# A convolutional decoder layer on eight cores: other tile lengths, one product a block in the last tile, two gates ahead in the first, a head without fillers between columns

## The chip, the cores and the metric

The program runs on all 8 cores of one Trainium2 chip. Each core computes one sequence of the batch, all with the same program, and nothing is exchanged. The metric is the device time of the slowest core in microseconds (us); the median of a few runs counts.

## The reference

A macaron block on x of 8 x 4096 x 1024 (float32), D_FF = 2816:

```python
h = x + 0.5 * swiglu(rmsnorm(x), ffn1)
z = rmsnorm(h) @ w_in          # 7 parts of 1024: a_val, a_gate, B, C, x, g_a, g_b
a = causal_dwconv31(a_val * sigmoid(a_gate)) + bias
y_a = silu(layernorm(a)) @ a_w_out
y_b = (B * causal_dwconv3(C * x)) @ b_w_out
h = h + (sigmoid(g_a) * y_a + sigmoid(g_b) * y_b) @ w_o
h = h + 0.5 * swiglu(rmsnorm(h), ffn2)
out = rmsnorm(h)
```

## The kernel before

**Tiles and layout.** Channels lie on the 128 partitions in 8 chunks (KC), tokens along the free dimension. A core's 4096 tokens are cut into five tiles, TL = 576, 960, 960, 960, 640. Every projection of a tile is made of *blocks*: a block is 128 output channels over all tokens of the tile, and it accumulates over k, 8 steps (11 for the down projections, whose 22 chunks are taken in two halves). Tokens of a tile go as two halves, h = 0 and 1, each into one bank of 512 float32 columns of a pair (ps0 to ps3 are four such pairs): each step of k is two products, with the same weights and half the tokens each. All of these are line 1068. Weights come from HBM as slabs (float32 there, bfloat16 on chip) into a ring of 8 slots; POOL issues the load of a slab (L1563) when the last block that used the slot's old slab is done, seven slabs ahead. A slab of 2048 columns holds two blocks of 8 steps.

**Stages of a tile**, by the names of the events: gate/up/down of FFN1; M norm (sq, sum, hi, lo, st, ln, ex), um (the normed input); branch A: ag, av (GLU), tha and glu, ci and 30 taps of the convolution per chunk on VectorE (L1441), lsum/lsq, the layer norm (mean, m2, var, ln, ex, nmr, lmul L1486, ladd L1493), aact on ScalarE (L1248); branch B: bx, bc, bb with cx, v0, v1, v2 (L1511), bact; gb and ob (t2, L1527), ga and oa (thc, t1 L1534, mm L1540), wo (hw, L1547), W norm, uf, FFN2, Y norm, fin, store. Before h is updated by wo it is read back from HBM (hld, L1607), where hst had put it after FFN1, since t2 uses its place.

**Order.** The program is unrolled. A planner (class Order) simulates the engines with a cost for each event and writes the order of TensorE, VectorE, ScalarE and SP; at run time each engine goes through its list strictly in that order and waits for semaphores. Units of FFN go (tile, which): (0,1) (1,1) (0,2) (2,1) (1,2) (3,1) (2,2) (4,1) (3,2) (4,2), with the mixer of tile m ahead of (m,2). TensorE's blocks are in two lists: *main*, and *side*, which holds the pairs ag, av. Side pairs of tile m+1 are let in by side_on (L282) from the end of wo of tile m, those of tile 0 at once; at most three convolutions are open (NAB), since each has a buffer. So tile 0's A branch runs on VectorE beside FFN1 of tile 1 and branch B of tile 0, and must be done when oa(0,0) comes. In the main list the gates of B run two ahead of ob (GB_LEAD), while each ga stands with its oa.

**Head and end.** x of tile 0 comes in four pieces (L1577), slab 0 and 1 in halves (L1556, L1557); the first gate and up blocks are computed together, column by column (L972), on x times the gain, as the norm's factor is put in afterwards (gs). Products on constants (L956, 512 columns) keep TensorE busy: 8 at the start, 4 behind the first piece, one after each of six columns. Then the sums of the squares (L1003) go to free quarters of banks. The last down half of tile 4 runs in two parts of tokens (ENDS, dh, L1031), each with its own sums (yst), ln and ex, two yf on VectorE (L1388) and two stores (L1589).

Of the kernel before, what the change touches and what calls it, by code (L numbers as in the profile page):

```python
# [9 lines left out]
AF = mybir.ActivationFunctionType  # L10
# [3 lines left out]
KC = 8  # L14
SEQ = 4096
TL = [576, 960, 960, 960, 640]
# [27 lines left out]
GB_LEAD = 2  # L44
NTH = 3
# [28 lines left out]
ENDS = [(0, 400), (400, 240)]  # L74

END_DIRECT = (2, KC)

# [77 lines left out]
class Order:  # L155
# [126 lines left out]
    def side_on(self, ev):  # L282
        return ev[1] == 0 or ("wo", ev[1] - 1, KC - 1) in self.end
# [54 lines left out]
def pe_ns(n, t):  # L338

    return n * (TL[t] / 2 / 2.4 + 2.5) * 1e-3  # L340
# [91 lines left out]
def make_order():  # L432
# [82 lines left out]
    def last_part():  # L515
        q, t = LQ, LT
        o.add("act", ("yld", 0), 1.5, [("silu", q, FC - 1)])
        for h, (_, n) in enumerate(ENDS):
# [23 lines left out]
            for c in range(2):  # L542
                o.add("dve", ("yf", c, h), 0.1 + 4 * us, [("yex", h)] + [("yg", k, h) for k in range(4 * c, 4 * c + 4)], 3)
                o.add("sp", ("yo", c, h), 3.3, [("yf", c, h)])
# [45 lines left out]
    def mixer_rest(m):  # L590
# [174 lines left out]
def build():  # L765
# [32 lines left out]
    with ExitStack() as st:  # L798
# [60 lines left out]
        def ps3(ev):  # L859
            n = TL[tile_of(ev)] // 2  # L860
            return in_slot(ev)[:].rearrange("p (h n) -> p h n", h=2)[:, :, 0:n]

        def two(ap):
            return ap.rearrange("p (h n) -> p h n", h=2)
# [88 lines left out]
        def tensor_program(pe):  # L953
# [8 lines left out]
            assert pe_seq[:2] == [("gate", 0, 0), ("up", 0, 0)]  # L962
# [15 lines left out]
            for ev in pe_seq[2:]:  # L978
                kind, t = ev[0], tile_of(ev)
                n, g = TL[t] // 2, group.get(ev, 0)  # L980
# [3 lines left out]
                if kind == "yst":  # L984
                    h = ev[1]
                    n = ENDS[h][1]
                    parts = []
                    if END_DIRECT[h] < KC:
                        pe.wait_ge(*done("ylo", h))
                        pe.wait_ge(*done("yhi", h))  # L990
                        parts = [fs_hi(("yhi", h), n), fs_lo(("yhi", h), n)]
                    for part in parts:
                        pe.matmul(ps[:, 0:n], lhsT=ones[:], rhs=part, start=(part is parts[0]), stop=False)
# [5 lines left out]
                if ev == ("st", "x", 0):  # L999
                    for k in range(KC):  # L1000
                        pe.wait_ge(*done("sq", "x", 0, k))
                        for i in range(4):
                            last = pe.matmul(first_sums(i), lhsT=ones[:], rhs=first_square(k)[:, i * TL[0] // 4:(i + 1) * TL[0] // 4],  # L1003
                                             start=(k == 0), stop=(k == KC - 1))
                    last.then_inc(s_step["st"], 1)
                    continue
                if kind == "st":
                    pe.wait_ge(*done("lo", *ev[1:]))
                    pe.wait_ge(*done("hi", *ev[1:]))
                    parts = [fs_hi(("hi",) + ev[1:], TL[t]), fs_lo(("hi",) + ev[1:], TL[t])]  # L1010
                    for k in range(KC - DIRECT.get(ev[1:], 0), KC):
                        pe.wait_ge(*done("sq", ev[1], t, k))
                        parts.append(fs_hi(("sq", ev[1], t, k), TL[t]))
                    for h in range(2):
                        for i, part in enumerate(parts):
                            last = pe.matmul(ps[:, h * BANK:h * BANK + n], lhsT=ones[:], rhs=part[:, h * n:(h + 1) * n],  # L1016
                                             start=(i == 0), stop=(i == len(parts) - 1))
# [18 lines left out]
                for k in range(nk):  # L1036
# [30 lines left out]
                    for h in range(2):  # L1067
# [4 lines left out]
        def scalar_program(act):  # L1072
# [4 lines left out]
            for ev in act_seq:  # L1077
# [97 lines left out]
                elif kind == "ln":  # L1175
                    _, n, t = ev
                    if n == "x" and t == 0:
                        act.wait_ge(*done("st", n, t))
                        for i in range(2):
                            src = psum[i][:].rearrange("p (h n) -> p h n", h=2)[:, :, TL[0] // 2:3 * TL[0] // 4]  # L1180
                            half_rs = rs[RS_OF[n, t]][:, i * TL[0] // 2:(i + 1) * TL[0] // 2]
                            last = act.activation(out=two(half_rs), in_=src, func=AF.Ln, bias=EPS, scale=1.0)
# [101 lines left out]
        def vector_program(dve):  # L1284
# [4 lines left out]
            for ev in dve_seq:  # L1289
# [275 lines left out]
        def sync_program(sp):  # L1565
            for ev in sp_seq:
# [16 lines left out]
                elif kind == "yo":  # L1583
# [30 lines left out]
            sp.wait_ge(s_end, 16 * 2 * len(ENDS))  # L1614
# [28 lines left out]
```

## Time and profile before

| | us |
|---|---|
| median of 3 runs (2997.44 to 2999.6) | 2997.96 |
| the profiled execution | 3012.69 |
| its span, slowest core (7), granted clock 0.994 | 3011.1 |
| spans of cores 0 to 3 | 2993.9 to 2995.9 |
| spans of cores 4 to 7, clock 0.992 to 0.994 | 3006.4 to 3011.1 |

PE is TensorE's products, PEld its weight loads, DVE VectorE, ACT ScalarE, SP the queue of plain transfers, POOL that of the weights. A timeline row gives a start, a length, and how many instructions of a kind follow one another (x16). A product's length reaches past the start of the next, so the spacing of starts is its cost. A row of a stretch gives its length, busy time of each engine, TensorE's granted clock (1.00 is 2.4 GHz), the share of the 16 DMA engines and GB/s. "Landing" is the time from issue to the last byte's arrival.

### The profile page before, as it was taken

The numbers are of one execution on the slowest core, as the hardware profiler recorded it, in microseconds if no ns is written. First come the engines' busy times: TensorE is split into PE (matmuls) and PEld (weight loads), VectorE is DVE, ScalarE is ACT, GpSimd is POOL, SyncE is SP. The second block draws the span as 40 slices with busy tenths as digits, with TensorE's granted clock in tenths as the row PEclk, the third lists the DMA queues.
The fourth block names the chain that finished last, engine by engine and source line by source line (L and its number), as shares of the span: only waits on it lengthen the run. The fifth ranks groups of instructions, "written<-read, shape, count | busy, mean of one in ns | idle before, by whom it ended". The sixth has DMA issues, their size and how long they took to land.

```text
span 3011.1 us, 47553 instructions; the slowest of 8 cores (2993.9 to 3011.1 us)
## 1 busy us (share of the span) xinstructions
PE 2988.5 (99%) x17154; PEld 1682.8 (56%) x17154; DVE 2391.3 (79%) x2477; ACT 791.6 (26%) x1035; POOL 318.4 (11%) x606
## 2 busy tenths in 40 slices
PE   8999999999999999999999999999999999999998
PEld 6755567775444444444444444445664454557676
DVE  4479996899999538999987337999998259999553
ACT  2221233322113314112123214212224141124313
POOL 1101011111001000000001000001111000011110
PEclk9999999999999999999999999999999999999999
DMA  9985499989546567547746566445975564549975
GB/s 176 175 176 97 74 171 165 195 131 196 90 66 134 86 142 145 85 72 154 148 77 133 89 124 145 83 82 104 196 138 94 101 124 70 103 74 166 167 113 99
DMA packets 110883, 373.14 MB, mean 124 GB/s; under 512 B 11968, under 2 KB 14144, under 8 KB 110656
## 3 DMA queue, kind: packets, MB, share of 16 engines
q0 software_dynamic: 86688, 277.91, 57.4%
q1 hardware_dynamic: 23680, 92.02, 9.7%
q8 instruction: 144, 2.36, 0.3%
q14 instruction: 83, 0.68, 0.1%
q10 hardware_dynamic: 288, 0.17, 0.0%
HBM read 614.37 MB, written 33.55 MB: 215 GB/s over the span
## 4 chain that ended last, share of the span: by engine, by line
PE 98%; DMA 1%; DVE 0%; issue 0%; ACT 0%; DVEq 0%; POOL 0%; ACTq 0%; SPq 0%; POOLq 0%
PE ps L1068 96%; PE ps L1031 1%; PE ps L1016 1%; DMA hT<-h 1%; DMA wslot<-wpack 0%; PE ps L972 0%; PE ps L1003 0%; DVEq L798 0%; PE ps L956 0%; DVE acc L1540 0%; DVE region L1534 0%; DVE hT L1547 0%; ACT fs L1160 0%; DVE uT L1425 0%; DVE region L1316 0%
## 5 line engine op out<-in xcount | busy, mean ns | idle before, releaser
L1068 PE MATMUL ps<-uT,wslot 128*128 128x480 bf16 (+2 forms) x11104 | 1964.1, 339 | 0.4 <-DVE uT L1425 0.4
L1068 PEld LDWEIGHTS ps<-uT,wslot 128*128 128x128 bf16 x11104 | 1089.6, 98 | 857.2 <-issue 0.8
L1441 DVE SCALAR_TENSOR_TENSOR acc<-abuf,vecs_sb,acc 128x960 f32<-128x960 f32 (+2 forms) x1200 | 1219.9, 1062 | 15.0 <-ACT acc L1227 2.7
L1068 PE MATMUL ps<-region,wslot 128*128 128x480 bf16 (+2 forms) x4016 | 716.5, 340 | 0.0
L1563 POOL DMA_DIRECT2D wslot<-wpack x598 | 315.8, 528 | 2645.3 <-PE ps L1068 2616.0
L1068 PEld LDWEIGHTS ps<-region,wslot 128*128 128x128 bf16 x4016 | 394.7, 98 | 312.5
L1091 ACT ACTIVATE ff<-ps 128x960 f32<-128x960 f32 (+2 forms) x197 | 171.7, 872 | 823.7 <-PE ps L1068 823.2
L1324 DVE TENSOR_TENSOR region<-ff,ps 128x960 bf16<-128x960 f32 (+2 forms) x219 | 218.7, 999 | 95.9 <-PE ps L1068 92.4
L1068 PE MATMUL ps<-acc,wslot 128*128 128x480 bf16 (+2 forms) x1632 | 278.2, 330 | 0.7 <-DVE acc L1540 0.4
L1068 PEld LDWEIGHTS ps<-acc,wslot 128*128 128x128 bf16 x1632 | 159.7, 98 | 112.4 <-issue 2.6
L1340 DVE SCALAR_TENSOR_TENSOR hT<-ps,hT 128x960 f32<-128x960 f32 (+2 forms) x136 | 141.3, 1039 | 12.6 <-PE ps L1068 12.5
L1282 ACT ACTIVATE region<-ps 128x960 f32<-128x960 f32 (+2 forms) x80 | 68.1, 852 | 316.1 <-PE ps L1068 316.0
L1534 DVE SCALAR_TENSOR_TENSOR region<-region,ps 128x960 f32<-128x960 f32 (+2 forms) x40 | 40.3, 1007 | 139.1 <-PE ps L1068 139.1
L1160 ACT ACTIVATE fs<-hT 128x960 f32<-128x960 f32 (+5 forms) x98 | 87.7, 895 | 225.2 <-DVE hT L1340 186.3
L1527 DVE SCALAR_TENSOR_TENSOR hT<-region,ps 128x960 f32<-128x960 f32 (+2 forms) x40 | 40.2, 1005 | 128.0 <-PE ps L1068 128.0
L1395 DVE TENSOR_TENSOR rs<-rs,fs 128x960 f32<-128x960 f32 (+2 forms) x116 | 119.6, 1031 | 24.6 <-ACT fs L1160 24.4
L1511 DVE SCALAR_TENSOR_TENSOR ff<-region,vecs_sb,ff 128x960 f32<-128x960 f32 (+2 forms) x80 | 85.1, 1064 | 12.2 <-ACT ff L1273 11.9
L1425 DVE SCALAR_TENSOR_TENSOR uT<-hT,vecs_sb,rs 128x960 bf16<-128x960 f32 (+2 forms) x88 | 87.8, 1040 | 7.3 <-ACT rs L1196 7.3
L1240 ACT ACTIVATE fs<-acc 128x960 f32<-128x960 f32 (+2 forms) x35 | 31.0, 885 | 184.9 <-DVE acc L1441 184.9
L1547 DVE SCALAR_TENSOR_TENSOR hT<-ps,hT 128x960 f32<-128x960 f32 (+2 forms) x40 | 40.4, 1009 | 33.4 <-PE ps L1068 30.8
L1204 ACT ACTIVATE abuf<-ps 128x960 f32<-128x960 f32 (+2 forms) x40 | 34.1, 853 | 98.9 <-PE ps L1068 87.6
L1501 DVE TENSOR_TENSOR region<-ff,ps 128x960 f32<-128x960 f32 (+2 forms) x40 | 40.1, 1001 | 24.4 <-PE ps L1068 24.2
(94 smaller groups left out, 984.8 us busy)
## 6 DMA issues: line engine op xcount, KB each, us to landing
wslot<-wpack POOLq DMA_DIRECT2D x398, 512.0 KB, 5.9
wslot<-wpack POOLq DMA_DIRECT2D x160, 352.0 KB, 4.3
region<-xT SPq DMA_DIRECT2D x32, 480.0 KB, 7.0
hT<-xT SPq DMA_DIRECT2D x12, 960.0 KB, 21.2
h<-hT SPq DMA_DIRECT2D x12, 960.0 KB, 10.2
hT<-h SPq DMA_DIRECT2D x12, 960.0 KB, 6.5
outT<-hT SPq DMA_DIRECT2D x12, 960.0 KB, 12.7
wslot<-wpack POOLq DMA_DIRECT2D x44, 256.0 KB, 5.9
```

The lines of the kernel that those rows point to most:

```text
L1068: last = pe.matmul(ps[:, h * BANK:h * BANK + n], lhsT=lhs, rhs=rhs[:, h * n:(h + 1) * n], start=(k == 0), stop=(k == nk - 1))
L1091: act.activation(out=two(ff_at(ev, TL[t])), in_=ps3(("gate", q, f)), func=AF.Silu).then_inc(mine, 1)
L1160: act.activation(out=dst, in_=src, func=AF.Square).then_inc(mine, 1)
L1282: act.activation(out=two(th_at(m, i, part)), in_=ps3(src), func=AF.Tanh, scale=0.5).then_inc(mine, 1)
L1324: dve.tensor_tensor(out=two(a_f(f, t)), in0=two(gated), in1=ps3(("up", q, f)), op=ALU.mult).then_inc(mine, 1)
L1340: dve.scalar_tensor_tensor(out=h, in0=new, scalar=0.5, in1=h, op0=ALU.mult, op1=ALU.add).then_inc(mine, 1)
L1395: dve.tensor_tensor(out=r, in0=r, in1=fs_at(("sq", n, t, k), TL[t]), op=ALU.add).then_inc(mine, 1)
L1425: dve.scalar_tensor_tensor(out=dst, in0=src, scalar=vcol(g + k), in1=rs[RS_OF[n, t]][:, 0:TL[t]], op0=ALU.mult, op1=ALU.mult).then_inc(min ...
L1441: dve.scalar_tensor_tensor(out=a, in0=ab_at(m, j, k, TL[m]), scalar=vcol(V_ADW + j * CA + k), in1=a, op0=ALU.mult, op1=ALU.add).then_inc(m ...
L1511: dve.scalar_tensor_tensor(out=v, in0=cx_at(m, j, k, TL[m]), scalar=vcol(V_BCW + j * CB + k), in1=v, op0=ALU.mult, op1=ALU.add).then_inc(m ...
L1547: dve.scalar_tensor_tensor(out=h, in0=ps3(("wo", m, i)), scalar=0.5, in1=h, op0=ALU.mult, op1=ALU.add).then_inc(mine, 1)
L1563: pool.dma_start(out=wslot[n % NW][:, 0:ne], in_=w_d[:, a:a + ne]).then_inc(s_w[n % NW], 16)
```

## The change

Tiles become 704, 960, 960, 960, 512. A tile of at most 512 tokens takes one product per step of k, in one bank (parts). In tile 0 two blocks ga go ahead of oa (GA_LEAD). The first pair ag, av of tile 1 may run before wo of tile 0 is done (side_on), and a pair that runs so early is never forced (ahead). The six products on constants between the first columns go; 8 and 5 are added behind the second and third piece of x. The sums of squares of tile 0 move into the first blocks, before their last two columns, and use both banks of ps3, so that up(0,1) waits for their logarithm. The last tile's parts are 304 and 208 tokens; the second is stored in four pieces (END_BATCH). The planner counts 7.3 us for reading h back in tile 0.

```diff
-TL = [576, 960, 960, 960, 640]
+TL = [704, 960, 960, 960, 512]
+GA_LEAD = (2, 0, 0, 0, 0)
-ENDS = [(0, 400), (400, 240)]
+ENDS = [(0, 304), (304, 208)]
+END_BATCH = (4, 2)
+def parts(n):
+    return 1 if n <= BANK else 2
...
-                if pool is self.side and s <= now + 0.01 and self.side_due(pool[i][0]):
+                if pool is self.side and s <= now + 0.01 and self.side_due(pool[i][0]) and not self.ahead(pool[i][0]):
...
     def side_on(self, ev):
-        return ev[1] == 0 or ("wo", ev[1] - 1, KC - 1) in self.end
+        return ev[1] == 0 or ev[2] < 1 and ev[1] == 1 or ("wo", ev[1] - 1, KC - 1) in self.end
+    def ahead(self, ev):
+        return ev[1] and ("wo", ev[1] - 1, KC - 1) not in self.end
...
-            o.main.append([("ga", m, i), ("oa", m, i)])
+        o.main += [[("ga", m, i)] for i in range(GA_LEAD[m])]
+        o.main += [[("ga", m, i + GA_LEAD[m]), ("oa", m, i)] for i in range(KC - GA_LEAD[m])]
+        o.main += [[("oa", m, i)] for i in range(KC - GA_LEAD[m], KC)]
         for c in range(4):
-            o.add("sp", ("hld", m, c), 3.3, [("mm", m, 2 * c + 1)])
+            o.add("sp", ("hld", m, c), 3.3 if m else 7.3, [("mm", m, 2 * c + 1)])
...
+            def first_sums_of_squares(n):
+                for k in range(KC):
+                    pe.wait_ge(*done("sq", "x", 0, k))
+                    for h in range(2):
+                        last = pe.matmul(psum[3][:, h * BANK:h * BANK + n], lhsT=ones[:], rhs=first_square(k)[:, h * n:(h + 1) * n],
+                                         start=(k == 0), stop=(k == KC - 1))
+                last.then_inc(s_step["st"], 1)
...
-            pe.wait_ge(*landed("hx", 0, 0))
-            warm(4)
+            for c, n in enumerate((4, 8, 5)):
+                pe.wait_ge(*landed("hx", 0, c))
+                warm(n)
...
-                if k < KC - 2:
-                    warm(1)
+                if k == KC - 3:
+                    first_sums_of_squares(n)
...
+                if ev == ("up", 0, 1):
+                    pe.wait_ge(*done("ln", "x", 0))
...
-                    for h in range(2):
+                    for h in range(nh):
                         last = pe.matmul(ps[:, h * BANK:h * BANK + n], lhsT=lhs, rhs=rhs[:, h * n:(h + 1) * n],
```

## Rows read from the trace of the kernel before

**Rows 1.** The page's busy times
```profile
PE 2988.5 (99%) x17154; PEld 1682.8 (56%) x17154; DVE 2391.3 (79%) x2477; ACT 791.6 (26%) x1035; POOL 318.4 (11%) x606
```

**Rows 2.** Waits of TensorE behind the head: us in total, times, longest
```profile
PE ps L1016 <- ACT fs L1160: 1.4, 2, 1.2
```

**Rows 3.** Timeline of TensorE: start us, us, engine, line, operation
```profile
1024.86 3.40 PE L1068 MATMUL ps<-uT,wslot 128*128 128x480 bf16 x16
1028.10 3.40 PE L1068 MATMUL ps<-region,wslot 128*128 128x480 bf16 x16
...
2821.85 2.34 PE L1068 MATMUL ps<-acc,wslot 128*128 128x320 bf16 x16
...
2824.02 2.34 PE L1068 MATMUL ps<-uT,wslot 128*128 128x320 bf16 x16
```

**Rows 4.** Groups of TensorE by form, tile 4's: count | busy us, mean ns | idle
```profile
L1068 PE MATMUL ps<-uT,wslot 128*128 128x320 bf16 x1952 | 270.6, 300 | 0.0
...
L1068 PE MATMUL ps<-region,wslot 128*128 128x320 bf16 x656 | 92.5, 303 | 0.0
...
L1068 PE MATMUL ps<-acc,wslot 128*128 128x320 bf16 x608 | 85.3, 301 | 0.4 <-ACT acc L1099 0.3 <-DVE acc L1540 0.2
```

**Rows 5.** Timeline of the head; a stretch (last columns: clock, DMA share, GB/s)
```profile
17.38 1.12 PE L972 MATMUL ps<-uT,wslot 128*128 128x288 bf16 x4 [7.01 <-DMA wslot<-wpack]
...
20.80 0.38 PE L956 MATMUL ps<-region,ones 128*128 128x512 bf16 x1
...
21.02 0.65 PE L972 MATMUL ps<-uT,wslot 128*128 128x288 bf16 x4
...
26.11 19.10 PE L1068 MATMUL ps<-uT,wslot 128*128 128x288 bf16 x147
...
12.00:14.00 2.00, 0.00 (x0) 0.00 (x0) 0.34 (x1) 0.56 (x1) 0.00 (x0) 1.00 0.99 249
```

**Rows 6.** Timeline at the first product of oa(0,0)
```profile
482.12 0.87 ACT L1248 ACTIVATE acc<-fs,vecs_sb 128x576 bf16<-128x576 f32 x1 [0.38 <-DVE fs L1493]
482.25 2.54 PE L1068 MATMUL ps<-acc,wslot 128*128 128x288 bf16 x16
```

**Rows 7.** VectorE in tile 0's A branch: stretch, groups, timeline
```profile
184.70:482.10 297.40, 297.40 (x1819) 177.89 (x1817) 288.98 (x374) 79.47 (x123) 34.56 (x66) 1.00 0.69 122
...
L1441 DVE SCALAR_TENSOR_TENSOR acc<-abuf,vecs_sb,acc 128x576 f32<-128x576 f32 x240 | 182.2, 808 | 4.1 <-ACT acc L1227 1.3
...
168.91 5.92 DVE L1425 SCALAR_TENSOR_TENSOR uT<-hT,vecs_sb,rs 128x576 bf16<-128x576 f32 x8
...
421.24 2.34 DVE L1425 SCALAR_TENSOR_TENSOR uT<-hT,vecs_sb,rs 128x960 bf16<-128x960 f32 x2
```

**Rows 8.** Loads of h for tile 0 (L1607, 480 to 540 us)
```profile
DMA to landing us min/median/max: 14.0/14.8/15.4
```

**Rows 9.** Stretches at 960, 576 tokens; slabs landing (L1563, 2750:2775); plain transfers
```profile
200.00:240.00 40.00, 40.00 (x212) 20.56 (x211) 39.58 (x52) 6.84 (x10) 3.69 (x7) 1.00 0.50 80
60.00:100.00 40.00, 40.00 (x329) 31.96 (x327) 19.55 (x26) 5.21 (x7) 6.34 (x12) 1.00 1.04 182
...
DMA to landing us min/median/max: 11.9/15.9/17.2
...
q1 hardware_dynamic: 23680, 92.02, 9.7%
```

**Rows 10.** Timeline of tile 3: last aact, and ob
```profile
2304.83 2.27 ACT L1248 ACTIVATE acc<-fs,vecs_sb 128x960 bf16<-128x960 f32 x2 [0.57 <-DVE fs L1493]
...
2341.63 3.40 PE L1068 MATMUL ps<-region,wslot 128*128 128x480 bf16 x16
```

**Rows 11.** The tail: last product; issues of the last stores, us to landing
```profile
3003.46 0.26 PE L996 MATMUL ps<-fs,ones 128*128 128x240 bf16 x1 [0.80 <-ACT fs L1111]
...
outT<-hT SPq DMA_DIRECT2D x2, 800.0 KB, 4.4
...
outT<-hT SPq DMA_DIRECT2D x2, 480.0 KB, 3.2
```

More of the change, by code:

```diff
@@ L338, in pe_ns @@
 def pe_ns(n, t):
-    return n * (TL[t] / 2 / 2.4 + 2.5) * 1e-3
+    return n / 2 * (TL[t] / 2.4 + 2.5 * parts(TL[t])) * 1e-3
 def act_us(t, extra=0.0):
@@ L541, in last_part @@
             o.add("act", ("yex", h), 0.1 + 0.8 * us, [("yln", h)])
-            for c in range(2):
-                o.add("dve", ("yf", c, h), 0.1 + 4 * us, [("yex", h)] + [("yg", k, h) for k in range(4 * c, 4 * c + 4)], 3)
+            w = END_BATCH[h]
+            for c in range(KC // w):
+                o.add("dve", ("yf", c, h), 0.1 + w * us, [("yex", h)] + [("yg", k, h) for k in range(w * c, w * c + w)], 3)
                 o.add("sp", ("yo", c, h), 3.3, [("yf", c, h)])
@@ L859, in ps3 @@
         def ps3(ev):
-            n = TL[tile_of(ev)] // 2
-            return in_slot(ev)[:].rearrange("p (h n) -> p h n", h=2)[:, :, 0:n]
+            h = parts(TL[tile_of(ev)])
+            return in_slot(ev)[:, 0:h * BANK].rearrange("p (h n) -> p h n", h=h)[:, :, 0:TL[tile_of(ev)] // h]
         def two(ap):
-            return ap.rearrange("p (h n) -> p h n", h=2)
+            return ap.rearrange("p (h n) -> p h n", h=parts(ap.shape[-1]))
         def a_f(f, t):
@@ L975, in tensor_program @@
                         last.then_inc(s_step[ev[0]], 1)
-                if k < KC - 2:
-                    warm(1)
-            for ev in pe_seq[2:]:
+                if k == KC - 3:
+                    first_sums_of_squares(n)
+            for ev in pe_seq[3:]:
                 kind, t = ev[0], tile_of(ev)
-                n, g = TL[t] // 2, group.get(ev, 0)
+                nh = parts(TL[t])
+                n, g = TL[t] // nh, group.get(ev, 0)
                 ps = psum[g % 4]
@@ L986, in tensor_program @@
                     n = ENDS[h][1]
-                    parts = []
+                    terms = []
                     if END_DIRECT[h] < KC:
@@ L990, in tensor_program @@
                         pe.wait_ge(*done("yhi", h))
-                        parts = [fs_hi(("yhi", h), n), fs_lo(("yhi", h), n)]
-                    for part in parts:
-                        pe.matmul(ps[:, 0:n], lhsT=ones[:], rhs=part, start=(part is parts[0]), stop=False)
+                        terms = [fs_hi(("yhi", h), n), fs_lo(("yhi", h), n)]
+                    for part in terms:
+                        pe.matmul(ps[:, 0:n], lhsT=ones[:], rhs=part, start=(part is terms[0]), stop=False)
                     for k in range(KC - END_DIRECT[h], KC):
@@ L998, in tensor_program @@
                     continue
[L999 to L1006, printed above, removed]
                 if kind == "st":
@@ L1009, in tensor_program @@
                     pe.wait_ge(*done("hi", *ev[1:]))
-                    parts = [fs_hi(("hi",) + ev[1:], TL[t]), fs_lo(("hi",) + ev[1:], TL[t])]
+                    terms = [fs_hi(("hi",) + ev[1:], TL[t]), fs_lo(("hi",) + ev[1:], TL[t])]
                     for k in range(KC - DIRECT.get(ev[1:], 0), KC):
                         pe.wait_ge(*done("sq", ev[1], t, k))
-                        parts.append(fs_hi(("sq", ev[1], t, k), TL[t]))
-                    for h in range(2):
-                        for i, part in enumerate(parts):
+                        terms.append(fs_hi(("sq", ev[1], t, k), TL[t]))
+                    for h in range(nh):
+                        for i, part in enumerate(terms):
                             last = pe.matmul(ps[:, h * BANK:h * BANK + n], lhsT=ones[:], rhs=part[:, h * n:(h + 1) * n],
-                                             start=(i == 0), stop=(i == len(parts) - 1))
+                                             start=(i == 0), stop=(i == len(terms) - 1))
                     last.then_inc(s_step["st"], 1)
@@ L1066, in tensor_program @@
                     lhs = w[:, (b0 + k) * 128:(b0 + k + 1) * 128]
-                    for h in range(2):
+                    for h in range(nh):
                         last = pe.matmul(ps[:, h * BANK:h * BANK + n], lhsT=lhs, rhs=rhs[:, h * n:(h + 1) * n],
@@ L1178, in scalar_program @@
                         act.wait_ge(*done("st", n, t))
[L1179 to L1182, printed above, removed]
+                        last = act.activation(out=two(rs[RS_OF[n, t]][:, 0:TL[t]]), in_=first_sums(), func=AF.Ln, bias=EPS, scale=1.0)
                         last.then_inc(mine, 1)
@@ L1382, in vector_program @@
                     dve.wait_ge(*done("yex", h))
-                    for k in range(4 * c, 4 * c + 4):
+                    b, n = ENDS[h]
+                    nk = END_BATCH[h]
+                    for k in range(nk * c, nk * c + nk):
                         dve.wait_ge(*done("yg", k, h))
-                    b, n = ENDS[h]
-                    a = hT[:, 4 * c:4 * c + 4, b:b + n]
-                    spread = end_part(rs[RS_OF["Y", LT]], h).unsqueeze(1).to_broadcast([128, 4, n])
+                    a = hT[:, nk * c:nk * c + nk, b:b + n]
+                    spread = end_part(rs[RS_OF["Y", LT]], h).unsqueeze(1).to_broadcast([128, nk, n])
                     dve.tensor_tensor(out=a, in0=a, in1=spread, op=ALU.mult).then_inc(mine, 1)
@@ L1613, in sync_program @@
                 sp.wait_ge(s_out[c], 16 * (NT - 1))
-            sp.wait_ge(s_end, 16 * 2 * len(ENDS))
+            sp.wait_ge(s_end, 16 * sum(KC // w for w in END_BATCH))
         block = st.enter_context(nc.Block())
```

14 lines of the change are left out of this document (7 added, 7 removed).

## The prediction

> **What bounds the kernel now.** I read the page first: TensorE is busy 99% of the span [rows 1]. Then its waits: behind the head the longest is 1.2 us [rows 2], so in the middle it waits for almost nothing. The time is thus the number of products times their spacing, plus a head and a tail. The spacing comes from starts of equal blocks of 16 products [rows 3]: 3.24 us for 480 columns and 2.17 for 320, so 202.5 and 135.6 ns, each its columns at 2.4 GHz plus about 2.5 ns; 288 columns are then 122.5 and 352 are 149.2. VectorE, 79% busy on the page, has stretches without a gap, of which one decides below.
>
> The sum is against the profiled execution, 3012.7 us (span 3011.1). That is 14.7 over the median of 2998.0: its die ran at clock 0.992 to 0.994, while cores 0 to 3 had spans of 2994 to 2996. A difference of a few us carries over one to one.
>
> **Fewer products.** The columns stay 4096 in all, so their own time doesn't change. Tile 4 has 1952 + 656 + 608 = 3216 products at L1068 [rows 4]. One per block leaves 1608, and 1608 fewer at 2.5 ns is 4.0 us. The dummies of 512 columns start their successor 0.22 us later [rows 5], so a full bank goes at the same rate. -4.0.
> The Trainium skill says otherwise (TensorE: Matmul & The Clock Gate, Back-to-back issue gap): in a stream with weight loads a product of 512 takes about 131 ns, less than its columns' time. As an estimate by that page of the skill, 1608 products would save 136 us more. The trace disagrees, with 0.22 us for 512 columns and 202.5 ns for 480.
>
> **The head.** Before, the first product starts at 17.38, and the third group of products at 26.11 [rows 5]. Useful in between are 32 products at 122.5 ns, 3.9 us, so the head costs 22.2 us, with the squares' sums (2.2) and six dummies in it. The first columns come 0.28 us apart per product at first and 0.16 later, that is, at 1.2 GHz after 7 us of idling: the 3.3 us to 20.7 cost 1.65. After, tile 0's x is 0.52 MB larger; at 249 GB/s [rows 5] the slab and x land 2.1 us later, at 19.5. The sums are 16 products of 352, 2.4 us, and wait for nothing: the last square is 2 x 0.76 us after the last piece of x, the sums start 3.6 after the first product. The dummies between columns (1.3 to 1.7 us) are gone; the 13 behind pieces 1 and 2 keep TensorE active for most of the time before, so I take 0.5 us at half clock. 19.5 + 0.5 + 2.4 = 22.4. +0.2, between -1.5 and +2. Up(0,1) now needs the bank pair of the sums and waits for their logarithm; 2 columns and a gate group (3.6 us) cover its 1.2.
>
> **Tile 0's A branch.** This is the large term. oa(0,0) needs all eight aact. The last of these starts at 482.12 and ends at 482.99; oa(0,0) starts at 482.25 and reaches its eighth k 1.7 us later [rows 6]. The slack is about 0.8 us. From the first glu (184.7) on, VectorE has no gap to give: 289.0 busy of 297.4, some 4 of the rest being the dependent chain of the layer norm [rows 7]. It issues 324 operations of tile 0's width there: 240 taps [rows 7], 16 of v1 and v2, 8 each of glu, cx, bact, t2, lmul and ladd, 14 sums and 6 of the norm. A back-to-back operation of 576 takes 0.73 us ((5.92 - 0.81)/7) and of 960 1.13 (2.34 - 1.21) [rows 7], so 128 tokens more cost 0.133 us each, together 43.1. ScalarE's steps at the end add 0.7.
> TensorE runs 55 blocks of tile 0 from there to oa(0,0) (14 of ag and av, 24 of B, 16 of gb and ob, one ga); each grows by 16 x 26.7 ns, together 23.5, and 0.2 for sums. Two more ga give 4.8. That leaves 43.8 - 28.5 - 0.8 = 14.5 us. The only other block let through is tile 1's first ag and av (side_on): 6.5 us at 960 columns, and its glu adds 1.1 to VectorE before the end. 14.5 - 6.5 + 1.1 = 9.1; VectorE waited about 0.8 us for TensorE's ob there, which goes. **A stall of 8.3 us** that no row of before shows. Its bounds: 3, if the pair's glu falls behind the end and the norm chain's 4 us of gaps fill, and 10, if no gap goes and ScalarE sets the pace of the last eight (about 0.87 us a step against 0.80). Everything behind oa(0,0) waits in order: wo, the FFN of tile 0, its stores; nothing later gives it back, as TensorE bounds there. After 7.0 idle us the rows show 1.65 us lost at 1.2 GHz; I add 1.6 (0 to 1.7).
>
> **h back and the norm after wo.** Tile 0's four loads of h took 14.0 to 15.4 us [rows 8], and TensorE's 1.2 us at the sums of W [rows 2] are what came of it. Wo is then 8 x 2.39 = 19.1 us instead of 15.7, and slabs are asked for less often, so that wait goes. With (1,0) spent earlier, four side blocks (13 us) and the sums (1.2) still cover ln, ex and eight uf, up to about 0.5. -0.8, between -1.4 and +1.
>
> **Transfers in tile 4.** A slab of 2048 columns costs 0.50 x 6.48 = 3.24 us of all 16 engines (at 960 tokens the share is 0.50 [rows 9]). Tile 4 asked for one in 4.35 us and will in 3.45: 94% of the engines. Tile 0 before ran with one in 3.92 and x for tile 1 beside it at 1.04, with no wait [rows 9]. But POOL asks seven slabs ahead: in B, where half are half slabs, that is 22.8 us before and 18.1 after, and under the stores of tile 3 (3.9 MB, at 292 us for 92 MB of plain transfers 12.5 us of the engines) slabs took up to 17.2 to land [rows 9]. The queue now drains at 6% and not 25%. Loads of h(4) may take the 14.8 of tile 0 [rows 8]; wo covers 13.8. Between 0 and 6; most of this lies just inside the lead. +1.0.
>
> **Covered at nothing.** In tile 3 FFN1 of tile 4 shrinks by 29 us of cover, VectorE's by 10; its last aact ends at 2307.1, while ob still runs at 2341.6 [rows 10]. Tile 4's own A branch gains slack (VectorE 43 less, TensorE 57 blocks x 0.45 = 26 less). Planned times (hld at 7.3) move no work. Without that cover each us missing would be a stall at oa(3,0).
>
> **The tail.** From the last product, 3003.46, to the end are 7.6 us [rows 11]. 208 columns for 240 make five steps 0.03 shorter, four yf of 416 take 2.0 for 2.2, and the last store has 208 KB instead of 480; 800 took 4.4 and 480 took 3.2 [rows 11], 0.37 per 100 KB, so 1.0 less, halved for two more issues behind each other. -0.8, between -1.5 and +0.5.
>
> Sum: -4.0 + 0.2 + 8.3 + 1.6 - 0.8 + 1.0 - 0.8 = +5.5. 3012.7 becomes 3018.2, and the median 2998.0 becomes **3003.5**.
>
> **Rivals.** The forecast (stall 3 to 10): chance 0.52.
> *The branch is covered.* The order that the planner writes has cover I don't see, or VectorE starts earlier: ag(0,0) went at a boundary 6.5 us after one that it just missed. Then 8.3 + 1.6 go: 2993.6, faster. For it: every wait in the middle is short now, which only a balanced order gives. Against: um(0) ends 1.1 us later, not earlier, and each of the 324 operations must come before. It decides once 10 us of cover are found. 0.28.
> *Transfers bound tile 4.* Tile 4's mixer needs 40 slabs, 130 us, and stores and h, 19, in 138; less seven slabs ahead. If the queue falls behind at the stores and again at h, some 6 us join: 3009.5, slower. For it: 17.2 us of landing at 75% load. Against: tile 0's FFN. It decides when landing passes 18.1. 0.15.
> *It isn't what it says*: products of 512 come no cheaper per block, by two weight loads or a bank shared with its reader; the 4.0 is lost: 3007.5. 0.04.
> *Consecutive products overlap within their columns*, so that a block costs less with one: 2867 by the figure of the Trainium skill above. The rows exclude it. 0.01.
>
> **How the numbers follow.** A measurement tells 0.2%, 6.0 us, from no change. The forecast spreads about +5.5 by 4 on either side: 0.02 faster, 0.26 same, 0.24 slower. Covered: 0.14 faster, 0.14 same. Transfers: 0.03 same, 0.12 slower. The last two: 0.01 faster, 0.02 same, 0.02 slower. Faster 0.17, same 0.45, slower 0.38. The range goes from 2990.5, 3 us under the covered case for its head and tail, to 3010.5, a us over the transfers; the outer parts of both and the last rival leave 0.18 out. The likeliest case alone: 2999 to 3009.
>
> **What would show it.** A wait of TensorE at L1068 for ScalarE's acc L1248 (or VectorE's fs L1493), of 8 us, near 546 us (482.25, 28 for FFN1 of tile 0, 35 for what follows it), with blocks of 480 columns right before it; VectorE's share 97% or more from tile 0's first tap on. Products of 512 start 215.8 ns apart. First product near 19.5. Slabs in tile 4 land in over 15 us. I am wrong if that wait is under 3 us, if TensorE waits for wslot in tile 4 by more than 3, or if the head moves by more than 2.

## The result, and the profile after it

The changed kernel takes 3022.5 us (median; 3020.7 to 3023.1 where nothing disturbed it) against 2997.9 for the kernel before on the same chip: a ratio of 1.0081, 95% interval 1.0070 to 1.0091. It is slower by 24.6 us. The forecast was 3003.5, with a range up to 3010.5.

In some executions, and in most of those of e2 to e6, a few cores ran at a lower granted clock and ended later; so beside the ratio, and in e2 to e6 in its place, I use the mean span of the cores with a granted clock of 0.994 or more. This mean moves by 0.3 to 4 us from one execution of a kernel to another, so that differences of under a microsecond say little. Its median over the executions is 2994.6 for the kernel before and 3017.9 for the changed one: +23.3 us.

The page after, busy times:

```profile
PE 2980.6 (99%) x15525; PEld 1517.8 (50%) x15525; DVE 2392.5 (79%) x2479; ACT 791.2 (26%) x1036; POOL 318.7 (11%) x606
```

The share of TensorE is still 99% as in [rows 1], and 1629 products are gone. The page doesn't show a loss of 25 us. TensorE's waits do (us in total, times, longest), all of the slowest core:

```profile
PE ps L1086 <- DMA wslot<-wpack: 6.5, 3, 2.5
PE ps L970 <- DMA hT<-xT: 5.2, 3, 4.4
PE ps L1086 <- ACT acc L1117: 5.2, 2, 4.1
PE ps L1086 <- DVE hT L1355: 4.9, 2, 3.6
PE ps L1086 <- DVE uT L1441: 3.1, 4, 1.5
PE ps L1086 <- DVE region L1339: 2.5, 3, 1.9
PE ps L1086 <- ACT acc L1263: 2.2, 4, 1.0
```

L1086 was L1068 before, where no wait of TensorE behind the head was longer than the 1.2 us at the sums, L1016 [rows 2]. L970 is the head. The others stand in five places. The first is the one that I forecast, oa(0,0), in TensorE's timeline:

```profile
541.65 0.46 PE L1086 MATMUL ps<-acc,wslot 128*128 128x352 bf16 x2
543.07 0.46 PE L1086 MATMUL ps<-acc,wslot 128*128 128x352 bf16 x2 [0.96 <-ACT acc L1263]
543.93 0.46 PE L1086 MATMUL ps<-acc,wslot 128*128 128x352 bf16 x2 [0.41 <-ACT acc L1263]
...
545.67 3.34 PE L1086 MATMUL ps<-acc,wslot 128*128 128x352 bf16 x8 [0.41 <-ACT acc L1263]
548.80 1.08 PE L1086 MATMUL ps<-uT,wslot 128*128 128x352 bf16 x3
```

Before, this block ran in one piece [rows 6]. Now each pair of products waits for its aact. The eight from 545.67 take 3.13 us up to the next block, where 8 x 149 ns would be 1.2: at 1.2 GHz they need 293 ns each, 2.3, and short waits between them are the rest. From the first glu of tile 0 to this block (us, then each engine's busy time) VectorE has hardly a gap:

```profile
203.00:541.00 338.00, 338.00 (x1912) 186.86 (x1910) 329.09 (x370) 83.81 (x122) 35.38 (x67) 1.00 0.69 114
```

329.1 of 338.0 busy, 97%, as in [rows 7] with 289.0 of 297.4. The second place is behind wo(0), at the sums and the eight uf of W; the other three lie in tile 4, the first of them in its FFN1:

```profile
602.76 1.35 PE L1032 MATMUL ps<-fs,ones 128*128 128x352 bf16 x8 [0.83 <-ACT fs L1178]
...
617.74 22.54 PE L1086 MATMUL ps<-uT,wslot 128*128 128x352 bf16 x150 [1.47 <-DVE uT L1441]
...
2250.31 3.61 PE L1086 MATMUL ps<-uT,wslot 128*128 128x512 bf16 x16 [1.35 <-DVE hT L1355]
2257.49 5.34 PE L1086 MATMUL ps<-uT,wslot 128*128 128x512 bf16 x24 [3.56 <-DVE hT L1355]
```

In FFN1 TensorE waits for the residuals (L1355). The other two are slabs in branch B, and the products that need the last h behind wo(4):

```profile
2820.68 1.89 PE L1086 MATMUL ps<-uT,wslot 128*128 128x512 bf16 x8 [1.83 <-DMA wslot<-wpack]
2826.46 1.89 PE L1086 MATMUL ps<-uT,wslot 128*128 128x512 bf16 x8 [2.16 <-DMA wslot<-wpack]
2832.55 3.47 PE L1086 MATMUL ps<-uT,wslot 128*128 128x512 bf16 x8 [2.48 <-DMA wslot<-wpack]
...
2877.54 13.77 PE L1086 MATMUL ps<-acc,wslot 128*128 128x512 bf16 x63 [0.30 <-DVE acc L1556]
2895.42 0.59 PE L1086 MATMUL ps<-acc,wslot 128*128 128x512 bf16 x1 [4.11 <-ACT acc L1117]
```

The last wait names ScalarE's pu (L1117, h times the gain for the first blocks of FFN2), but this stood on hw, and hw on the load of h. And L1355 was itself held by a transfer: the residual's line shows who made VectorE idle, and that TensorE then waited.

```profile
L1355 DVE SCALAR_TENSOR_TENSOR hT<-ps,hT x9: 672/683/693, 2236.4 to 2299.2; 128x512 f32<-128x512 f32 x9
its engine sat idle before it (us, times) until:
  DMA hT<-xT: 8.7, 3
who waited for it (us, times):
  ACT rs L1178: 7.9, 1
  PE ps L1086: 4.9, 2
```

Waits alone undercount, since some 3 to 10 us at 1.2 GHz follow many of the longer ones. So I take, of each kernel's profiled execution, the starts of all products, and call lost what is between two starts beyond the first one's columns at 2.4 GHz plus 2.5 ns. Mean over the undisturbed cores with all records (of before, cores 0 to 3), in us. "Work" is the sum of columns at 2.4 GHz plus 2.5 ns; "span" is the figure above, over all timed executions.

```
                  head  A(0)  W(0)  FFN1(4) uf(3)  B(4)  wo(4) other   work    span
before            13.7   0.4   0.7    0.0    0.6    1.1   0.0   1.2   2967.4  2994.6
after              9.9   6.2   3.0    7.5    2.1    5.3   8.7   1.1   2965.0  3017.9
e2 two products   10.1   6.5   3.4    7.1    2.0    4.8   7.9   1.0   2969.0  3020.4
e3 half slabs     10.4   6.1   3.0    0.0    2.1    0.2   1.2   1.1   2965.0  2998.0
e4 fewer taps     10.3   0.0   3.4    6.5    2.1    5.0   9.1   1.4   2965.0  3011.3
e5 no early pair  10.3  11.1   0.9    6.7    2.1    5.4   9.1   1.1   2965.0  3020.5
e6 no gates ahead 10.5  10.6   1.8    7.3    2.2    5.1   8.5   1.2   2965.0  3021.4
e7 no h back      10.4   6.2   3.9    6.8    2.1    4.8   1.3   1.2   2965.0  3010.8
e8 short store    10.1   6.0   3.1    0.0    2.1    5.5   8.6   1.0   2965.0  3010.6
e11 640 .. 576     9.9   0.3   5.9    3.1    1.1    2.1   2.3   1.3   2969.0  3005.0
e12 few dummies   13.5   0.0   0.0    0.0    0.6    1.1   0.0   1.4   2966.1  2991.9
e13 old lengths    9.1   0.0   0.0    0.0    0.6    1.1   0.0   1.4   2968.9  2990.0
```

After against before: lost +26.1, work -2.4, behind the last product -1.1: +22.6, and the spans of the same cores in the profiled executions differ by as much. Over all executions the spans say +23.3. Of it 20.4 us are three stages of tile 4.

### The profile page after: what moved, and what is told of

Read it like the earlier page. It is cut to its first block, busy times and chain, and to the rows that moved or that the text cites. A ratio compares the mean times of both kernels' runs of the same rounds, so it can differ in the third digit from the quotient of the medians.

```text
span 3021.1 us, 44307 instructions; the slowest of 8 cores (3015.1 to 3021.1 us)
## 1 busy us (share of the span) xinstructions
PE 2980.6 (99%) x15525; PEld 1517.8 (50%) x15525; DVE 2392.5 (79%) x2479; ACT 791.2 (26%) x1036; POOL 318.7 (11%) x606
## 4 chain that ended last, share of the span: by engine, by line
PE 92%; DMA 4%; DVE 2%; issue 1%; ACT 0%; DVEq 0%; SPq 0%; ACTq 0%; POOLq 0%
PE ps L1086 90%; DMA hT<-xT 1%; DMA hT<-h 1%; DVE acc L1457 1%; DMA wslot<-wpack 1%; PE ps L1032 1%; PE ps L1049 1%; DMA outT<-hT 1%; DVE uT L1441 0%; DVE acc L1502 0%; DVE hT L1441 0%; PE ps L995 0%; DVE region L1339 0%; ACT acc L1263 0%; DVE hT L1355 0%
## 5 line engine op out<-in xcount | busy, mean ns | idle before, releaser
L1086 PE MATMUL ps<-uT,wslot 128*128 128x480 bf16 (+2 forms) x10128 | 1965.1, 356 | 15.0 <-DMA wslot<-wpack 6.5
L1086 PEld LDWEIGHTS ps<-uT,wslot 128*128 128x128 bf16 x10128 | 990.9, 98 | 971.9 <-issue 22.5
L1086 PE MATMUL ps<-region,wslot 128*128 128x480 bf16 (+2 forms) x3688 | 716.1, 355 | 1.9 <-DVE region L1339 1.9
L1086 PEld LDWEIGHTS ps<-region,wslot 128*128 128x128 bf16 x3688 | 360.8, 98 | 348.2 <-issue 2.9
L1086 PE MATMUL ps<-acc,wslot 128*128 128x480 bf16 (+2 forms) x1328 | 269.9, 361 | 8.1 <-ACT acc L1117 5.2
L1339 DVE TENSOR_TENSOR region<-ff,ps 128x960 bf16<-128x960 f32 (+2 forms) x219 | 218.1, 996 | 70.8 <-PE ps L1086 67.4
L1086 PEld LDWEIGHTS ps<-acc,wslot 128*128 128x128 bf16 x1328 | 129.4, 98 | 142.3 <-issue 15.4
L1355 DVE SCALAR_TENSOR_TENSOR hT<-ps,hT 128x960 f32<-128x960 f32 (+2 forms) x136 | 142.1, 1045 | 20.9 <-PE ps L1086 12.0
L1441 DVE SCALAR_TENSOR_TENSOR uT<-hT,vecs_sb,rs 128x960 bf16<-128x960 f32 (+2 forms) x88 | 88.9, 1052 | 2.6 <-ACT rs L1211 2.5
L1563 DVE SCALAR_TENSOR_TENSOR hT<-ps,hT 128x960 f32<-128x960 f32 (+2 forms) x40 | 40.3, 1008 | 33.6 <-PE ps L1086 27.5
```

Of the source, the lines that this page charges most:

```text
L1086: last = pe.matmul(ps[:, h * BANK:h * BANK + n], lhsT=lhs, rhs=rhs[:, h * n:(h + 1) * n], start=(k == 0), stop=(k == nk - 1))
L1339: dve.tensor_tensor(out=two(a_f(f, t)), in0=two(gated), in1=ps3(("up", q, f)), op=ALU.mult).then_inc(mine, 1)
L1355: dve.scalar_tensor_tensor(out=h, in0=new, scalar=0.5, in1=h, op0=ALU.mult, op1=ALU.add).then_inc(mine, 1)
L1441: dve.scalar_tensor_tensor(out=dst, in0=src, scalar=vcol(g + k), in1=rs[RS_OF[n, t]][:, 0:TL[t]], op0=ALU.mult, op1=ALU.mult).then_inc(min ...
```

## The experiments

Each starts from the changed kernel (e12 from e13), and is read from the table's row and from its waits. In e3, e4, e7 and e8 the edit changes some of the results or leaves them out; their expectations say which.

**e1 and e13: the old lengths.**

```
-TL = [704, 960, 960, 960, 512]
+TL = [576, 960, 960, 960, 640]
-ENDS = [(0, 304), (304, 208)]
+ENDS = [(0, 400), (400, 240)]
```

> The changed kernel with the lengths of before put back (576, 960, 960, 960, 640 tokens, the end in parts of 400 and 240). The head without dummies, A's two gates ahead in tile 0, tile 1's first pair let through and the planned time of h's loads stay. My theory: all of the loss hangs on the lengths. Of the changed kernel's accounts only the shorter head (1.7 us) is left, and the stores of the tail in eight and two: 2994 to 2998, ratio to before 0.998 to 1.000. Rival: the early pair, the gates ahead or the head's new order cost by themselves what the changed kernel lost in the A branch and behind it (6.4 + 3): then 3003 to 3010. Every stall in tile 4 (23 us in all) should be gone by my theory.

> The kernel with the old lengths and all the rest of the change once more, in more rounds, since it is the fastest so far: 2992 to 2993, ratio to before 0.998 to 0.9985 where the runs are undisturbed. Rival: the 5 us were chance: ratio 0.9995 or more.

e1 gave a ratio of 1.0006 with a wide interval (0.9968 to 1.0044). e13, the same kernel in more executions, gave 2992.7 us, ratio 0.9983 (0.9973 to 0.9992), a little under the 2994 to 2998 first expected. Every stall in the middle is gone. With these lengths the early pair, the gates ahead and the head's order cost nothing; all of the loss hangs on the lengths. This version beats both kernels, by 5 us and 30.

**e2: two products a block in tile 4.**

```
 def parts(n):
-    return 1 if n <= BANK else 2
+    return 2
```

> The changed kernel with two products a block in tile 4 too (256 columns each instead of one of 512), everything else and the planned times as they are apart from the 2.5 ns of the second product. By the spacing that I used (columns at 2.4 GHz plus 2.5 ns) 1608 more products cost 4.0 us: 3026.5, ratio to the changed kernel 1.0013. Where TensorE waits for transfers in tile 4 the slower blocks are partly hidden: then 3024.5 to 3026. Rival: one product a block of a full bank saved nothing (the bank is held by both sides, or the load of weights is exposed): then 3022.5 or less.

Products of 256 columns start 109.2 ns apart, so two take 218.4 for the 215.8 of one of 512. By this the work grows by 4.0 us; the lost time falls by 1.0, and the mean span grows by 2.5, somewhat more than it moves by itself. The saving is thus of the forecast size in the spacing, and where tile 4 waits for transfers the faster products give some of it back.

**e3: half of each slab in tile 4.**

```
+                tile = UNITS[loads[n][1]][0] if key[0] in ("gu", "dn") else loads[n][1]
+                if tile == LT:
+                    ne //= 2
                 pool.dma_start(out=wslot[n % NW][:, 0:ne], in_=w_d[:, a:a + ne])
```

> The changed kernel with only the first half of each slab of weights of tile 4 loaded (the second half of each keeps what the slot held, so tile 4's numbers are other ones; every product and every other operation is as before). The theory: in tile 4 the transfers set the time, 19.5 us in three places (x(4) late in FFN1 by 7.5, slabs in B by 4.6 over before, h back and the blocks after wo by 7.4). With half of the slabs' bytes all three should go but for the part of x(4) that comes from its late issue: 3003 to 3008. Rival: the short stages have too little cover for the latency of a chain (store, load, residual, sums), and the bytes in flight don't matter: then only the waits for slabs go, 3016 to 3020.

The mean span falls from 3017.9 to 2998.0, and the three stages of tile 4 lose 1.4 us instead of 21.5, with every operation as before. TensorE's waits, core 0:

```profile
PE ps L970 <- DMA hT<-xT: 5.4, 2, 4.7
PE ps L1086 <- DVE uT L1441: 3.1, 4, 1.5
PE ps L1086 <- ACT acc L1263: 3.0, 6, 1.0
```

Neither slabs nor L1355 are left, and L1117 is down to 0.4. The windows over FFN1(4) and B(4) of tile 4 (last columns: clock, DMA share, GB/s), first of the changed kernel, then of e3, both core 0:

```profile
2240.00:2320.00 80.00, 75.41 (x339) 33.42 (x338) 74.06 (x82) 15.02 (x24) 12.72 (x24) 0.96 0.95 166
2780.00:2850.00 70.00, 67.07 (x304) 29.73 (x303) 40.41 (x56) 26.64 (x48) 11.66 (x22) 0.98 1.00 184
```

```profile
2240.00:2320.00 80.00, 80.00 (x376) 36.64 (x375) 79.79 (x87) 19.20 (x30) 13.25 (x25) 1.00 0.70 114
2780.00:2850.00 70.00, 70.00 (x327) 31.76 (x325) 37.59 (x52) 22.93 (x42) 12.19 (x23) 1.00 0.82 149
```

So the bytes in flight set these stages, and the rival of short cover falls as a cause by itself. That even x(4) came in time was more than I expected (3003 to 3008).

**e8 and e7: which transfer was late.** In e8 the store of tile 2's results is cut to 64 tokens; in e7 h(4) isn't loaded, and hw of tile 4 doesn't wait for it.

```
+                    if t == LT - 2:
...
+                        sp.dma_start(out=dst, in_=hT[:, 2 * c:2 * c + 2, 0:64]).then_inc(s_out[c], 16)
+                        continue
                     sp.dma_start(out=pair(out_d, t, c), in_=h_pair(t, c)).then_inc(s_out[c], 16)
```

> The changed kernel with only 64 tokens of each of tile 2's final results stored (the store and its semaphore stay, 3.8 MB of the bytes go, the output of tile 2 is not written). The theory: x(4) may be loaded into the buffer only when tile 2's results are out of it; the stores take 9 to 15 us, the loads 23 to 29, beside slabs asked for every 3.45 us. With short stores x(4) is asked for about 10 us earlier and shares the engines with less: the 8.1 us of waits in FFN1 of tile 4 go to under 2, and the time falls by 6 to 8, to 3014 to 3016. Rival: the loads of x(4) are slow by the slabs ahead of them alone, and the buffer is not what matters: then over 4 us of the waits stay.

```
                     sp.wait_ge(*landed("hst", m, c))
+                    if m == LT:
+                        continue
                     sp.dma_start(out=h_pair(m, c), in_=pair(h_d, m, c)).then_inc(s_hld[c], 16)
```

> The changed kernel without the four loads of h for tile 4, and hw of tile 4 without a wait for them (its numbers are other ones; hT then holds what t2 and the product left). The theory: of the 9.0 us that TensorE loses behind wo(4) all but the 1.1 to 1.5 of the other waits come from the last h being late: the time falls by 7 to 8, to 3014 to 3015.5. In B nothing changes (5.7), as h isn't back yet there. Rival: the wait behind wo(4) is one of the chain of the norm itself (hw, squares, sums, ln, ex, uf), which 8 blocks of 3.45 us cover too short: then it falls by under 3.

Each takes away its own stage and no other: e8 FFN1(4) (7.5 to 0.0), e7 wo(4) (8.7 to 1.3); the ratios are 1.0053 (1.0033 to 1.0073) and 1.0056 (1.0036 to 1.0076), each 7 us under the changed kernel by the spans. The issues of the transfers in question and their landing (KB, median us), first the changed kernel (core 6, 2195 to 2262), then e8 on core 0:

```profile
outT<-hT SPq DMA_DIRECT2D x4, 960.0 KB, 14.6
hT<-xT SPq DMA_DIRECT2D x4, 512.0 KB, 24.4
```

```profile
hT<-xT SPq DMA_DIRECT2D x4, 512.0 KB, 13.6
outT<-hT SPq DMA_DIRECT2D x4, 64.0 KB, 3.3
```

Store and load follow each other in one buffer: 15 + 24 = 39 us, and then the residual. For the kernel before the issue line of the load (first and last start), its landings, and the first residual, all on core 0, are

```profile
L1577 SPq DMA_DIRECT2D hT<-xT x4: 368/379/402, 2112.8 to 2129.3; - x4
...
DMA to landing us min/median/max: 23.7/24.9/25.8
...
2144.70 0.81 DVE L1340 SCALAR_TENSOR_TENSOR hT<-ps,hT 128x640 f32<-128x640 f32 x1
```

That is the same chain, 25 us a piece at 640 KB. The first piece landed at 2112.8 + 25.8 = 2138.6 at the latest, 6 us before its residual; the last at 2155.1, 7.5 us before the seventh residual, which started at 2162.6. With 512 tokens the chain stays (24.4 for 512 KB, beside slabs that are asked for more often), while FFN1(4) comes to its residuals 10 us sooner: from the first store to the first residual are 40.5 us before (2104.2 to 2144.7) and 34.2 in the changed kernel (2202.2 to 2236.4 on core 6), of which VectorE stood 3.6 waiting for x. For h the landing itself doubled: L1624 (L1607 before), first the changed kernel (core 6), then the kernel before (core 0):

```profile
L1624 SPq DMA_DIRECT2D hT<-h x3: 359/360/377, 2863.7 to 2877.5; - x3
...
  DVE hT L1563: 6.1, 2
```

```profile
L1607 SPq DMA_DIRECT2D hT<-h x3: 360/360/377, 2805.6 to 2823.0; - x3
...
DMA to landing us min/median/max: 7.2/8.4/9.0
```

After, they landed in 13.9 to 16.0; in e3 the last of the four took 5.1.

**e4, e5, e6: the branch A of tile 0.** e4 starts tile 0's taps at k = 3, e5 takes `ev[2] < 1 and ev[1] == 1` out of the rule for side blocks, and e6 changes one line:

```
-            for k in range(1, CA):
+            for k in range(first_tap(m), CA):
```

```
-        return ev[1] == 0 or ev[2] < 1 and ev[1] == 1 or ("wo", ev[1] - 1, KC - 1) in self.end
+        return ev[1] == 0 or ("wo", ev[1] - 1, KC - 1) in self.end
```

```
-GA_LEAD = (2, 0, 0, 0, 0)
+GA_LEAD = (0, 0, 0, 0, 0)
```

> The changed kernel without taps 1 and 2 of each of the eight chunks of A in tile 0 (16 of VectorE's operations there, 16 x 0.86 = 13.8 us; tile 0's numbers are other ones, and a tap's input is not summed). The theory: VectorE's amount in tile 0's A branch makes the 5.1 us wait and the 1.7 us at 1.2 GHz behind it. With 13.8 us less of it both go: 6.4 us, 3016, ratio to the changed kernel 0.9979. Rival: the last value of the branch is set by something that doesn't shrink with it (TensorE's own order, the norm's chain): the wait stays over 3 us and the time within 2 us of 3022.

> The changed kernel without the early pair: tile 1's first ag and av wait for the end of tile 0's wo again. The theory: the pair's two blocks (6.5 us at 960 columns) are cover in tile 0's A branch, at the price of one glu of tile 1 (1.1 us of VectorE), and were then missing behind wo, where TensorE now loses 3.1 us at the norm W. So the wait at oa(0,0) grows by 5.4 to 10 to 11 us and the 3.1 behind wo go to under 1: 3024 to 3026, about 2.5 over the changed kernel. Rival: the glu falls ahead of the branch's end and puts off what it was to cover: then the wait grows by under 2 and the time comes out at or below the changed kernel's 3022.

> The changed kernel with A's gates not ahead in tile 0 (one ga ahead of oa(0,0), not three). The theory: two blocks of 16 x 149.2 ns, 4.8 us of cover, go; VectorE's amount is the same, so the wait at oa(0,0) grows from 5 to 10 us: 3026 to 3027.5. Rival: the last two aact are set by ScalarE, which would have two tanh of gates less ahead of them and finish earlier: then the growth is under 3, 3025 or less.

e4 ends the whole stall: 6.2 to 0.0, and the span falls by 6.6. VectorE's amount sets it. e5: the stall grows by 4.9 (5.4 expected), and W's norm falls from 3.0 to 0.9; together +2.6 in the span. e6: the stall grows by 4.4 of 4.8, and W falls by 1.2; the span grows by 3.5 (4 to 5.5 expected). TensorE's waits of e5 (core 0) and e6 (core 4) show the stall in one piece, before the first product rather than between pairs:

```profile
PE ps L1086 <- ACT acc L1263: 5.9, 1, 5.9
```

```profile
PE ps L1086 <- ACT acc L1263: 5.2, 1, 5.2
```

The early pair is cover as forecast, but its price is behind wo(0): the norm's chain has two blocks less over it, and in e5 the waits for uf there are gone (all waits for L1441 come to 1.4 us on core 0, to 3.1 in the changed kernel). A longer stall seems to give transfers time as well: in e5 and e6 the h of tile 0 lands in 8.5 and 8.8 us (median of two), after in 16.0, and in e6 the wait at the sums (L1032) is down to 0.2 on core 4.

**e11: half the step.**

```
-TL = [704, 960, 960, 960, 512]
+TL = [640, 960, 960, 960, 576]
-ENDS = [(0, 304), (304, 208)]
+ENDS = [(0, 352), (352, 224)]
```

> The changed kernel with 640, 960, 960, 960 and 576 tokens, the end in parts of 352 and 224; tile 4 has two products a block again. Half of the step in length. The theory: the A branch's balance moves by 7.6 us for 64 tokens and the wait was 5.1, so it is gone; in tile 4 a slab costs 3.24 us of the engines against 3.88 between requests (83%, not 94%), where before had 75% without a wait. So both losses are thresholds between 512 and 576, and between 640 and 704 tokens: 2991 to 2995. Rival: the losses grow evenly with the length; then about half of 25 us is there: 3002 to 3006.

Ratio 1.0039 (1.0024 to 1.0054), 3008.5 to 3010.8 us, mean span 3005.0: above both ranges, and about half of the loss, as the rival has it. For A(0) the threshold holds (0.3). For tile 4 it doesn't: 7.5 us in its three stages, 6.4 over before, a third of the full step's 20.4. W(0) is the worst of all kernels:

```profile
568.47 2.29 PE L1032 MATMUL ps<-fs,ones 128*128 128x320 bf16 x8 [3.84 <-ACT fs L1178]
```

h(0) landed in 14.9 to 19.3 us there, and no stall ahead of wo gave it time. Why it took longer than after (13.8 to 17.1) stays open.

**e10: the lengths turned round.**

```
-TL = [704, 960, 960, 960, 512]
+TL = [512, 960, 960, 960, 704]
-ENDS = [(0, 304), (304, 208)]
+ENDS = [(0, 464), (464, 240)]
```

> The changed kernel with the lengths turned round: 512, 960, 960, 960 and 704 tokens, the end in parts of 464 and 240, and the head's products in one part as tile 0 is now one bank wide. It keeps the 4.0 us of the products. By the theory so far the A branch of tile 0 waits no more (VectorE has 192 tokens less of it) and tile 4, at 4.82 us a slab, has no waits for transfers (22 us less). What it asks anew is slabs every 3.45 us in tile 0, where x(1) and h(0) move too. If those transfers fit, as the lead over TensorE is seven slabs and h(0) is small: 2990 to 2993. Rival: it is the short tile itself, wherever it stands, that the transfers can't feed: waits for slabs, x(1) or h back of 6 to 20 us in tile 0, 2998 to 3012.

Ratio 1.0085 (1.0072 to 1.0098), no better than the changed kernel and above the rival's 2998 to 3012. Work is 2964.5, but some 13 us are lost in and just behind FFN1(0), 11 around wo(0) and 11 at oa(4,0). From its waits, core 0, and a stretch of FFN1(0):

```profile
PE ps L1087 <- DVE uT L1442: 7.5, 4, 4.5
PE ps L1087 <- DMA wslot<-wpack: 5.5, 7, 1.9
PE ps L1087 <- ACT acc L1264: 4.7, 1, 4.7
```

```profile
40.00:140.00 100.00, 94.38 (x432) 41.38 (x431) 46.63 (x63) 25.68 (x35) 16.93 (x32) 1.00 1.04 188
```

Both halves of the story moved with the lengths: the tile of 512 waits for transfers (share 1.04), the tile of 704 waits at its own branch A. It is the length, not the place.

**e12: the head without its 13 dummies.**

```
-            for c, n in enumerate((4, 8, 5)):
+            for c, n in enumerate((4, 0, 0)):
```

> The kernel with the old lengths and the new head, of which the eight and five dummies behind the second and third piece of x are taken out again (four behind the first piece stay). The theory: these 13 keep TensorE at 2.4 GHz up to the first columns; without them the first columns start at the same time but run at 1.2 GHz again for 3 to 4 us: 1.5 to 2 us more than the kernel with the old lengths, 2993.5 to 2994.5. Rival: the head's gain is from the order (sums after column five, no dummies between columns) alone; then within 0.5 us of it.

To be compared with e13, whose lengths it has: 2995.0 us, ratio to before 0.9989 (0.9979 to 0.9999), mean span 1.9 over e13's. The first 24 products, first e13, then e12:

```profile
16.74 3.10 PE L995 MATMUL ps<-uT,wslot 128*128 128x288 bf16 x24
```

```profile
16.85 5.48 PE L995 MATMUL ps<-uT,wslot 128*128 128x288 bf16 x24 [7.78 <-DMA wslot<-wpack]
```

They start within 0.1 us of each other, and behind an idle 7.8 us take 2.4 us more. The rest of the head's gain would be its order, which no run tried by itself.

## Why the prediction was wrong, step by step

- **Fewer products, -4.0: right.** Work fell by 4.0 less 1.5 for seven more dummies. A product starts 215.8 ns after one of 512 columns. The Trainium skill (TensorE: Matmul & The Clock Gate, Back-to-back issue gap) has about 131 ns for it in a stream with weight loads, and N/2.4 + 2.5 ns for a single one; the runs show the second.
- **The head, +0.2: measured -2.3** (lost 13.7 to 9.9, dummies +1.5). The slab and x did not land 2 us later: the first columns start at 17.2 on core 6 and 17.7 on core 0, not 19.5; and the dummies bring full clock from the first product on (e12), where I took 0.5 us off for it.
- **Tile 0's stall, 8.3 + 1.6: measured 5.8.** Mechanism shown by e4; cover of pair and gates sized nearly rightly, 4.9 and 4.4 for 5.4 and 4.8 (e5, e6). But the two terms miss in opposite ways: on core 6 the waits are 3.5 us and the products at 1.2 GHz cost 2.9. The wait was forecast too long by a term of the balance. Between the first glu and oa(0,0) TensorE ran 996 products of 480 columns (core 6), before 932: four blocks more, of which I had counted the early pair. The other two are a gate and an up of tile 1's FFN1 that now fall behind the first glu (VectorE's products for it, L1324 and now L1339, are 19 for 18). They are 6.5 us of cover for 1.1 of VectorE: 8.3 - 6.5 + 1.1 = 2.9. Of the rival "the branch is covered" this much was right: the planner's order had cover that I didn't see.
- **h back and W's norm, -0.8: measured +2.3.** I said that four side blocks still cover the chain. With two more (e5) the waits for uf are gone; the wait at the sums went in e6, where h landed sooner.
- **Transfers in tile 4, +1.0 of 0 to 6: measured +20.4.** This is the step that failed. I asked whether slabs come in time and answered with a mean load (75% to 94%) and the lead of seven slabs. That was the wrong question twice. First, the load wasn't 75% where it matters: before, on core 0, the stretch over B already stood at 0.99 and FFN1(4) at 0.81.

```profile
2150.00:2230.00 80.00, 80.00 (x591) 57.63 (x589) 79.38 (x80) 12.71 (x17) 11.66 (x22) 1.00 0.81 135
2750.00:2820.00 70.00, 70.00 (x518) 50.44 (x516) 42.15 (x55) 25.81 (x33) 8.48 (x16) 1.00 0.99 168
```

  Second, slabs have a lead, but x(4) and h(4) have none: they are asked for when their buffer comes free, and share the engines with whatever slabs are asked for. x(4) doesn't stand in my prediction at all (7.5 us). For h(4) I had 14.8 landing against 13.8 of wo, thus 1 us; it landed in 16, and hw, pu and the spell at 1.2 GHz behind it made 8.7. Slabs in B cost 4.2. The Trainium skill (DMA: Bandwidth & Descriptors, Queues, rings and completion order) says that an engine takes turns between its queues, a packet at a time. The trace fits this: in e3, where as many packets of slabs hold fewer bytes, x(4) took 15.7 us to land, not 24.4. The turns themselves no run here shows.
- **Covered at nothing:** tile 3's branch A held, as I said. The uf after its norm lost 1.5 us more (waits of 0.83 and 0.56 at L1086 for L1441); it goes with tile 4's length (1.1 in e11, 0.6 in e13), and no run tried its cause.
- **The tail, -0.8: measured -1.1.**

Together +5.5 forecast and, in the table's cores, +22.6 measured. The 17.1 missed are tile 4's transfers +19.4, W +3.1 and uf(3) +1.5, less 4.1 for the stall, 2.5 for the head and 0.3 for the tail. So slower came out as forecast, but mostly not by the forecast's mechanism. All three signs that I had named for being wrong are there: the wait at the A branch is under 3 us (2.2 by the page's rows), tile 4 waits for wslot by 6.5, and the head moved by more than 2.

The rival "transfers bound tile 4", at 0.15 and 6 us, had the right mechanism for a part of it. For slabs in B it decides as it said, when landing passes 18.1. Those issued from 2800 to 2815 on core 6 landed in

```profile
DMA to landing us min/median/max: 12.8/22.1/26.7
```

and the three waits in B are theirs. But that is 4.2 us; the other 16.2 come where what has no lead lands later than its cover.

## What to carry to other kernels

Shortening a tile shortens every cover in it, but not the weights that it streams. Before you make the shortest stage shorter, list each transfer that is asked for inside it (activations in, a spill back, results out ahead of them), not the prefetched stream alone, and set its landing time in the window where it runs against the work that covers it; a DMA share near 1 in a window without a wait, as B had before at 0.99, warns that little slack is left. And a gain that is sure (4 us of fewer products) may be bought with slack that no row shows as a cost.

## What the runs showed of the hardware

A piece of x needed 24 to 25 us to land beside full slabs, whether it had 640 KB (before) or 512 KB (after), 15.7 beside half slabs and 13.6 where it was asked for without full stores ahead of it. With the DMA share at 1.00 the engines moved 184 GB/s in B(4), while the head's stretch had 249 at 0.99 [rows 5]: share, not bytes, says when they are full. Waits of much the same length left TensorE at either level: up to 2257.49 it waited 4.30 us on core 0 and 3.56 on core 6, and then had

```profile
2258.00:2260.00 2.00, 2.00 (x6) 0.61 (x5) 2.00 (x3) 0.00 (x0) 0.00 (x0) 0.50 0.98 164
```

on core 0, 1.2 GHz by the clock column, but 1.00 in that stretch on core 6. Behind 7.8 idle us in the head the first 24 products took 5.48 us instead of 3.10.
